# Fourteen convolution taps placed earlier in VectorE's program

**Trace summary.** One profiled execution on the slowest core, in us unless ns is written; L12 is line 12 of the kernel. 1 busy time (PEld: TensorE's weight loads), 2 busy tenths in 40 slices (PEclk: granted clock), 3 DMA queues, 4 the chain that ended last, 5 costly groups with the idle time before them and its releaser, 6 DMA issues.

```text
span 1938.7 us, 25427 instructions
## 1 busy us (share of the span) xinstructions
PE 1854.2 (96%) x9199; PEld 1430.2 (74%) x9199; DVE 1494.7 (77%) x1842; ACT 1160.8 (60%) x1358; POOL 33.6 (2%) x58
## 2 busy tenths in 40 slices
PE   4999999999999999998999999999999999999995
PEld 1786455777868864557788888888888888888884
DVE  1447967754565479576998989989999899898997
ACT  2453225444445523252877878888788788887883
POOL 2000010000000000000000000000000000000000
PEclk9999999999999999998999999999999999999998
DMA  9666335476678352344899999999999999999992
GB/s 348 228 218 217 136 137 185 162 260 217 242 267 286 131 176 103 110 189 147 303 375 357 358 346 360 368 348 357 369 331 371 350 352 364 345 366 350 356 357 87
DMA packets 227187, 529.67 MB, mean 273 GB/s; under 512 B 4968, under 2 KB 7520, under 8 KB 227120
## 3 DMA queue, kind: packets, MB, share of 16 engines
q1 hardware_dynamic: 223136, 518.01, 74.0%
q0 software_dynamic: 3072, 8.78, 1.5%
q10 hardware_dynamic: 912, 1.97, 0.3%
HBM read 526.12 MB, written 2.62 MB: 273 GB/s over the span
## 4 chain that ended last, share of the span: by engine, by line
PE 85%; DVE 8%; DMA 3%; ACT 2%; issue 1%; ACTq 0%; SPq 0%; DVEq 0%
PE ps L898 21%; PE ps L899 21%; PE ps L900 21%; PE ps L828 6%; DVE arena L2080 3%; PE ps L849 2%; PE ps L852 2%; PE ps L851 2%; PE ps L1305 2%; PE ps L885 2%; PE ps L862 2%; PE ps L1326 1%; DMA ring<-in_w_br_na 1%; DMA ring<-in_w_mod 1%; PE ps L1158 1%
## 5 line engine op out<-in xcount | busy, mean ns | idle before, releaser
L2417 DVE TENSOR_TENSOR arena_r<-ring,arena_r 128x1024 fp32r<-128x1024 f32 x672 | 802.3, 1223 | 71.5 <-ACT arena_r L1784 38.7
L1784 ACT ACTIVATE arena_r<-ring 128x1024 fp32r<-128x1024 f32 x672 | 705.5, 1060 | 172.1 <-PE ps L900 149.7
L898 PE MATMUL ps<-arena_r 128*128 128x512 f32 (+1 forms) x1720 | 677.4, 394 | 13.4 <-DVE arena_r L1838 6.1
L899 PE MATMUL ps<-arena_r 128*128 128x512 f32 (+1 forms) x1720 | 668.5, 389 | 0.0
L900 PE MATMUL ps<-arena_r 128*128 128x512 f32 (+1 forms) x1752 | 638.0, 389 | 0.0
L898 PEld LDWEIGHTS ps<-arena_r 128*128 128x128 f32 x1720 | 324.5, 189 | 82.8 <-issue 14.3
L900 PEld LDWEIGHTS ps<-arena_r 128*128 128x128 f32 x1752 | 330.2, 188 | 69.3
L899 PEld LDWEIGHTS ps<-arena_r 128*128 128x128 f32 x1720 | 324.7, 189 | 64.0 <-issue 0.2
L1838 DVE TENSOR_TENSOR arena_r<-ring,arena_r 128x1024 fp32r<-128x1024 f32 (+1 forms) x134 | 158.7, 1193 | 167.2 <-ACT arena_r L1458 166.7
L1458 ACT ACTIVATE arena_r<-ring 128x1024 fp32r<-128x1024 f32 (+1 forms) x134 | 137.6, 1033 | 178.3 <-PE ps L900 127.6
L828 PE MATMUL ps<-ring,hT 128*128 128x512 f32 x384 | 169.2, 597 | 0.0
(11 more groups left out here) (271 smaller groups left out, 1444.6 us busy)
## 6 DMA issues: line engine op xcount, KB each, us to landing
ring<-in_moe_w_gate SPq DMA_DIRECT2D x56, 2048.0 KB, 7.8
ring<-in_moe_w_up SPq DMA_DIRECT2D x56, 2048.0 KB, 8.1
ring<-in_moe_w_down SPq DMA_DIRECT2D x56, 2048.0 KB, 9.5
ring<-in_w_in SPq DMA_DIRECT2D x28, 2048.0 KB, 10.0
ring<-in_w_mod SPq DMA_DIRECT2D x24, 2048.0 KB, 8.1
ring<-in_ffd_w_gate SPq DMA_DIRECT2D x5, 2048.0 KB, 13.9
ring<-in_ffd_w_up SPq DMA_DIRECT2D x5, 2048.0 KB, 7.7
ring<-in_ffd_w_down SPq DMA_DIRECT2D x5, 2048.0 KB, 7.5
```

What stands on the lines that cost most here:

```text
L898: mm(o_, hi, w_hi[:, n], start=start, stop=False)
L899: mm(o_, hi, w_lo[:, n], start=False, stop=False)
L1784: act_(split_part(j)[0], raw_part(j), ACT.Copy).then_inc(part_hi, 1)
L2417: V.tensor_tensor(w_lo, raw_part(j), w_hi.bitcast(F32), ALU.subtract).then_inc(part_lo, 1)
```

**Old kernel.**

| what | value |
|---|---|
| time, median of 3 runs | 1935.33 us (1933.25 to 1942.14) |
| the profiled execution's own time | 1940.53 us |
| its span | 1938.7 us |
| TensorE (PE) busy | 1854.2 us, 96% |
| VectorE (DVE) busy | 1494.7 us, 77% |
| ScalarE (ACT) busy | 1160.8 us, 60% |
| the chain that ended last | PE 85%, DVE 8%, DMA 3%, ACT 2% |
| taps in that chain (L2080) | 3% of the span |

**Reference program.**

```python
z = jnp.einsum('bld,dn->bln', h, lp['w_in'])
qa, ka, va, ra, gda, qb, kb, vb, cvi, mg = jnp.split(z, offs, axis=-1)
...
glog = jnp.einsum('blnr,nrk->blnk', gda.reshape(b_, l_, 2, GLA_GATE_RANK), lp['gla_w_gup']) + lp['gla_b_g']
...
o, s_f, s_b = _gla_bidir(qa, ka, va, glog[:, :, 0], glog[:, :, 1], s0[:, 0], s0[:, 1])
...
def _conv_module(u, lp):
    a, gt = jnp.split(u, 2, -1)
    z = (a * jax.nn.sigmoid(gt)).astype(jnp.float32)
    w = lp['cv_w'].astype(jnp.float32)[:, None, :]
    z = lax.conv_general_dilated(z, w, (1,), [(CONV_K // 2, CONV_K // 2)],
                                 dimension_numbers=('NWC', 'WIO', 'NWC'),
                                 feature_group_count=CONV_CH) + lp['cv_b']
    z = jax.nn.silu(_ln(z, lp['cv_ln_g'], lp['cv_ln_b']))
    return z @ lp['w_br_cv']
```

**Modification.**

`conv_taps` is defined earlier, with its body unchanged. VectorE now computes taps 0 and 1 ahead of the copy of `gdaT`, and that copy stands ahead of the low halves of the key weights (`kb`); taps 2 to 4 stand between the four parts of those low halves, 5 and 6 ahead of the two waits for the softplus, 7 to 11 ahead of the first `gla_prepare`, and 12 and 13 in it, ahead of its wait for the exponentials. The remaining taps are dealt out anew: 14 to 19, 20 to 25, 26 to 28 and 29 to 30.

```diff
+                def conv_taps(t0, t1):
...
                 for kind in ("vb", "r", "cva", "cvg", "qk"):
                     lo_unit(kind)
...
-                lo_unit("kb")
+                conv_taps(0, 2)
                 await_product(dv, "gda", l)
                 free(V.tensor_copy(gdaT[0:32, :], bank(("gda", l))[0:32, 0:T]), "gda", l)
+                for q in range(4):
+                    lo_part(l, "kb", q)
+                    if q < 3:
+                        conv_taps(2 + q, 3 + q)
                 await_product(dv, "q", l)
...
                     lg, tmp = glog[:, g * 512:(g + 1) * 512], gtmp[:, g * 512:(g + 1) * 512]
+                    conv_taps(5 + g, 6 + g)
                     st.next(glog_soft)
...
                     st.done(V.tensor_scalar(karg, karg, EXP_CAP, None, ALU.min), args_ready)
                     if g:
-                        conv_taps(22, 28)
+                        conv_taps(26, 29)
+                    else:
+                        conv_taps(12, 14)
                     st.next(exps_ready)
...
+                conv_taps(7, 12)
                 await_product(dv, "qb", l, 1)
                 gla_prepare(0)
-                conv_taps(0, 12)
+                conv_taps(14, 20)
                 gla_mask(0)
                 gla_carry(0)
-                conv_taps(12, 22)
+                conv_taps(20, 26)
                 gla_norm(0)
                 gla_prepare(1)
-                conv_taps(28, TAPS)
+                conv_taps(29, TAPS)
                 gla_mask(1)
```

More of the change, by code:

```diff
@@ L1900, in _ @@
                             lo_unit("v")
+                def conv_taps(t0, t1):
+                    if t0 == 0 and l:
+                        await_product(dv, "y", l - 1, 2, 1, 1)
+                    a4 = acc.rearrange("p (g c t) -> p c g t", g=G, c=CC)
+                    for t in range(t0, t1):
+                        for c in range(CC):
+                            src = z4[:, c, :, t:t + P]
+                            w = vecs[:, 144 + 124 * l + t * CC + c:145 + 124 * l + t * CC + c]
+                            if t == 0:
+                                ins = V.tensor_scalar(a4[:, c], src, w, vecs[:, vl + 48 + c:vl + 49 + c], ALU.mult, ALU.add)
+                            else:
+                                ins = V.scalar_tensor_tensor(out=a4[:, c], in0=src, scalar=w, in1=a4[:, c],
+                                                             op0=ALU.mult, op1=ALU.add)
+                            if t == TAPS - 1 and c == CC - 1:
+                                ins.then_inc(conv_summed, 1)
+                            else:
+                                lag(ins, CC - 1)
                 for kind in ("vb", "r", "cva", "cvg", "qk"):
@@ L2067, in gla_norm @@
                     st.done(V.tensor_tensor(og, og, r[:, g * 512:(g + 1) * 512], ALU.mult), o_ready)
[L2069 to L2085, removed]
                 def conv_norm():
```

**Effect.** Change in run time: -0.42%.

| | median | runs |
|---|---|---|
| the kernel before | 1938.24 us (1932.69 to 1942.67) | 9 |
| the changed kernel | 1929.80 us (1928.04 to 1931.22) | 9 |

The ratio is 0.9958, with a 95% interval of 0.9944 to 0.9972: about 8.1 us less, 5.4 to 10.9. Beside the first three runs, known ahead of the prediction (1935.33 us), the median of the kernel before is 2.9 us higher over nine.

A forecast was written before the change was run, and what follows sets the result against it. TensorE was taken to set the mixer's end, VectorE delaying it only at waits. About 9 us in layer 1 and some 2.3 in layer 0 sum to 11 to 12 us less: 1924 us, range 1918 to 1932.

The forecast's parts named there:

- the 22 us of moved taps: VectorE's fourteen moved taps, some 22 us a layer; little of it was said to lie on the path, the gain being the waits.
- The terms of layer 1: Layer 1's mixer: TensorE's waits for VectorE and the slow clock after them were to go, together about 9 us.
- The first two terms: Layer 1, gate product: 2.7 us of waiting for the copy of gdaT, plus about 1.5 us of slow clock.
- The tail's waits: Layer 1: 1.1 us before the key transposes, plus some 1.4 of the 1.7 us before the second output product.
- The last term: Layer 1, state products after the second output product: an estimated 2.5 us, as eight ran at 1.05 us.
- That the gains add up: Both layers: the saved waits and slow clock were summed, about 9 and some 2.3, to 11 to 12 us.
- The term of layer 0: Layer 0's mixer: about 0.8 us at the first wait, mostly filled by a modulation unit, and 1.5 at the tail; some 2.3.
- the later stages moving along: Stages after the mixer, fed by products of TensorE, were to move along with the sum of 11 to 12 us.
- The way in which it might have ended slower: Key weights' low halves: taps run later than ScalarE's pace, the key product starves, a few us a layer, 1946 us; slower 0.03.

**Why the prediction was right in the main, and which term was off.**

**The main cause.** The gain is layer 1's: with the change in layer 1 alone the kernel took 1929.5 us against 1939.5 us of the kernel before, ratio 0.9946 (0.9933 to 0.9959), and the change in both layers gave 0.9958 and 0.9960. In that layer TensorE's three waits for VectorE are gone, with the slow clock behind them: 2.7 us for the copy of gdaT ahead of the product that makes the decay gates, and 1.1 and 1.7 us at the tail (the key transposes and the second group's output product), for VectorE's chain with the taps in it. The mixer, counted here from the low-rank product to the modulation unit behind the first branch's products, took 178.6 us before and 167.9 us after.

**That the 22 us of moved taps are not the gain, but only the waits.** Right. With 29 of the 31 taps left out of the changed kernel it took 1930.8 us, like the changed kernel, and the mixer of layer 1 the same 167.9 us.

**The terms of layer 1: 2.7 us for the copy and about 1.5 for the slow gate product, some 2.5 at the tail, an estimated 2.5 for the slow state products; about 9 in all.** Right in kind and a little short in sum, 9.2 us against 10.7 between the first two profiles and 10.5 by the runs with layer 1 alone changed (interval 7.9 to 13.0). The first two terms measured 4.7 us: that much longer was layer 1's mixer with the taps moved and the copy left in its place (172.6 against 167.9 us). The tail's waits measured 3.2 us: with the copy moved alone they were all still there, at the full clock, and the mixer took 171.1 us. The last term is the unsteady one. Of three profiled kernels with the same two waits at the tail, the kernel before had the slow clock there (about 2.8 us, what is left of the 10.7), the one with the change in layer 0 alone some 1.5 us less of it, and the one with the copy moved alone none.

**That the gains add up.** Right for the waits of layer 1, not for the slow clock at the tail. The copy moved alone took 7.5 us off that mixer, the taps moved alone 6.0, and both together 10.7 and not 13.5. The 2.8 us between are the slow clock at the tail, which was absent with either alone. By the runs the copy alone was worth 6.4 us, the taps alone 3.9; of the taps' 6.0 us 3.0 were lost behind the mixer, in the stretch with the attention's value products at the lower clock.

**The term of layer 0: 0.8 us for the copy and 1.5 at the tail, some 2.3, with the later stages moving along.** This step failed. The mixer of layer 0 did get 1.9 us shorter (177.3 to 175.5 us), about 0.9 for the copy and 0.9 for the taps: no row stood for the 1.5 at the tail, where the trace before counts a wait of 0.7 us. But the next stage did not move along. The stretch from that modulation unit to the first product with the attention branch's output weights went from 35.0 to 37.6 us. With the change in layer 0 alone the kernel took 1.9 us more than before (ratio 1.0010, 1.0001 to 1.0020), where the prediction had 2.3 us less. The attention's value products, behind TensorE's wait for the softmax, ran in a stretch at a granted clock of 0.50, the lower level: 3.71 us for 32 matmuls instead of 1.99. Some 0.8 of the 2.6 us are not layer 0's by the profile of the kernel with layer 1 alone changed, where that stretch took 35.8 us.

The Trainium skill, page "TensorE: Matmul & The Clock Gate", section "What's actually happening", says of TensorE's clock gate that "the default state is throttled, and activity releases the throttle". The trace agrees that the engine had gaps just before: it waited 2.1 us for the softmax and 0.8 us for a copy of its transposes. But the kernel before had the same gaps (2.3 and 0.8 us) and kept the full clock there, so the gaps alone don't tell where the clock falls. In the other seven profiles the clock did fall, around the end of the softmax wait; in the three where half of layer 0's change or none was made it was back ahead of the value products, in the four with the whole of it not. Why the slow stretch reaches further there isn't shown by these runs and stays open.

**The time itself.** 1924 us was forecast and 1929.8 measured, inside the range of 1918 to 1932. Of the 5.8 us between, 2.9 are the kernel before, whose median rose from 1935.3 us over three runs to 1938.2 over nine. The other 2.9 are the gain: 8.4 us between the medians instead of 11.3. Two errors partly cancel in it. Layer 0 came out 4.2 us worse than its term (1.9 more in place of 2.3 less), and layer 1 some 1.5 us better (10.7 against 9.2). That the sum came so near is in part luck. The larger chance, 0.62, was on faster: the interval of the ratio, 0.9944 to 0.9972, lies wholly below 1, for a gain of 0.4%. Whoever asks for 2% before saying faster would call it the same, which had 0.35.

**The way in which it might have ended slower** was that taps between the low halves run later than ScalarE's pace and hold up the key weights. It did not happen: with the taps moved alone the wait for gdaT, which stood behind those low halves, was 2.8 us against 2.7. The pace itself was read wrongly, without harm: ScalarE's copies of the high halves take 1.06 us each, and ahead of each it waits some 1.8 us for TensorE to release an earlier part.

**What to carry to other kernels.**

A long chain on a second engine that ran beside the bound engine was worth only the waits that it caused there, plus what the clock did behind them: 10.7 us in a layer for some 22 us of moved taps. So sum the bound engine's waits, not the instructions that are moved. Move the small result that the bound engine waits for ahead of bulk work, and put the bulk where the second engine idles at another engine's pace. And when a stage of TensorE ends a little earlier, look at the granted clock in the next stage with gaps: here a gain of 1.9 us went there.

**What the runs showed of the hardware.**

The place and length of TensorE's slow stretches changed with small changes of the program and cost as much as the waits themselves. The same 32 value products took 1.99 or 3.71 us; in layer 0 it was 3.71 in four profiles of four with the whole change made in that layer, and 1.99 in four of four with half of it or none, with waits of 2.0 to 2.6 and 0.8 us ahead of them in all eight.

The kernel before scattered over 10 us (1932.7 to 1942.7) and the changed one over 3 us (1928.0 to 1931.2). The scatter goes with the place of the copy of gdaT and not with the number of waits. The three kernels that have the copy early in both layers scattered over 2.2 to 3.2 us (5 to 9 runs each time), the one with the copy moved alone among them, which keeps the waits at the tail of both layers. Those that have it late in one layer or in both scattered over 5.4 to 10 us (6 to 17 runs). Why isn't shown.
